# Small vectors moved ahead of the large loads, weight splits moved behind the last attention output, even scores in three f32r products

### What does this kernel compute?

```python
def sandwich_layer(x, ctx, c, c_ctx, mixer, ffn, last, w_mod, b_mod, g_pre_mix, ...):
    m_lat = jnp.split(jax.nn.silu(c)[:, None, :] @ w_mod + b_mod, N_MOD, axis=-1)
    m_ctx = jnp.split(jax.nn.silu(c_ctx) @ w_mod + b_mod, N_MOD, axis=-1)
    y_lat, y_ctx = mixer(modulate(x, g_pre_mix, m_lat[0], m_lat[1]),
                         modulate(ctx, g_pre_mix, m_ctx[0], m_ctx[1]), last)
    ...

def even_mixer(...):
    qa, ka, va, qb, kb, vb = project(h_lat)          # h @ w_in, heads of 64
    ...                                              # rotary on q and k
    # per head: scores = (q * 64**-0.5) @ k.T, softmax (B heads: window and sink), @ v
    y_lat = jnp.concatenate([o_a, o_b], axis=-1) @ w_out
```

### Which lines change?

The seven vectors of the even layer go out on SyncE's queue behind the constants and ahead of the tokens; the five of the odd layer go out on GpSimd's queue. TensorE does the first three modulation slots ahead of the first norm, and turns the odd layer's vectors later. The turned queries and keys are written as a high f32r part (ScalarE, ten copies) and a low part (VectorE, ten subtractions) into the idle weight buffers, and each score is three f32r products in place of one f32 product. Since these buffers are in use until the last scores, the first weight splits of the output projection move behind them: on ScalarE one at step 33 and two at step 35, on VectorE all three at step 35.

```diff
+        qk_hi, qk_lo = (w[:].rearrange("p a b -> p (a b)")[:, 0:10 * N].rearrange("p (i n) -> p i n", n=N) for w in (whi, wlo))
...
-                if plan["even"] and at in (pairs - 1, pairs, pairs + 3):
-                    split_to(WOUT0_S + min(at - pairs + 1, 2))
+                if plan["even"] and at in (pairs + 1, pairs + 3):
+                    split_to(WOUT0_S + at - pairs - 1)
+        def load_vectors(eng, layer, rows, loaded):
+            eng.dma_start(rows[0:48, :], a[f"{layer}_b_mod"].rearrange("o (r p) -> (o r) p", p=P)).then_inc(loaded, 16)
+            for i, g in enumerate(("pre_mix", "post_mix", "pre_ffn", "post_ffn")):
+                eng.dma_start(rows[48 + 8 * i:56 + 8 * i, :],
+                              a[f"{layer}_g_{g}"].rearrange("o (r p) -> (o r) p", p=P)).then_inc(loaded, 16)
...
             sp.dma_start(const[:], a["constants"]).then_inc(const_loaded, 16)
+            sp.dma_start(vrow0[80:88, :], a["c"].rearrange("o (r p) -> (o r) p", p=P)).then_inc(vec_loaded, 16)
+            sp.dma_start(vrow0[88:96, :], a["c_ctx"].rearrange("(r p) -> r p", p=P)).then_inc(vec_loaded, 16)
+            load_vectors(sp, "e", vrow0, vec_loaded)
             sp.dma_start(x_lat[:], a["x"].rearrange("o (t p) d -> p (o t) d", p=P)).then_inc(x_loaded, 16)
...
+            load_vectors(pool, "o", vrow1, misc_loaded)
             pool.dma_start(w_router[:], a["o_w_router"].rearrange("o (k p) e -> p (o k) e", p=P)).then_inc(misc_loaded, 16)
...
-                act.activation(qk_t[:, i, :], ps[:, TURN_BANKS[i], :], ACT.Copy,
+                act.activation(qk_hi[:, i, :], ps[:, TURN_BANKS[i], :], ACT.Copy,
                                scale=SCALE if i % 5 < 4 else 1.0).then_inc(qk["act"], 1)
-            for i in range(5):
+            for i in range(10):
                 turned_copy(i)
-            turned_copy(6)
-            turned_copy(8)
...
-                    if plan["even"] and at in (pairs - 1, pairs, pairs + 3):
-                        split_to(WOUT0_S + min(at - pairs + 1, 2))
+                    if plan["even"] and at == pairs + 3:
+                        split_to(WOUT0_S + 2)
...
-            for i in (5, 7, 9):
-                dve.wait_ge(qk["t"], i + 1)
-                dve.tensor_scalar(qk_t[:, i, :], ps[:, TURN_BANKS[i], :], SCALE if i % 5 < 4 else 1.0, None,
-                                  ALU.mult).then_inc(qk["dve"], 1)
+            for i in range(10):
+                dve.wait_ge(qk["act"], i + 1)
+                dve.scalar_tensor_tensor(qk_lo[:, i, :], ps[:, TURN_BANKS[i], :], SCALE if i % 5 < 4 else 1.0,
+                                         qk_hi[:, i, :].bitcast(F32), ALU.mult, ALU.subtract).then_inc(qk["dve"], 1)
...
+                parts = ((qk_hi, qk_hi), (qk_hi, qk_lo), (qk_lo, qk_hi)) if plan["even"] else ()
+                for x, (q, k) in enumerate(parts):
+                    for i in range(2):
+                        h = head_of(plan, at, i)
                         half, col, key0 = h // 4, 5 * (g % 2), 0 if t < LAT_TILES else SEQ
                         rows = slice(DH * half, DH * (half + 1))
-                        ins = pe.matmul(out, qk_t[rows, col + h % 4, t * P:(t + 1) * P], qk_t[rows, col + 4, key0:N],
-                                        start=True, stop=not masked)
...
+                        ins = pe.matmul(ps[:, 2 * (at % 2) + i, 0:nkeys(plan, g)], q[rows, col + h % 4, t * P:(t + 1) * P],
+                                        k[rows, col + 4, key0:N], start=x == 0, stop=x == 2 and not masked)
...
-            pe.wait_ge(vec_loaded, 16 * 12)
+            pe.wait_ge(vec_loaded, 16 * 7)
             pe.wait_ge(const_loaded, 16)
             pe.transpose(ps[:, 0, 0:96], vrow0[:], ident[0:96, 0:96]).then_inc(st["vt"], 1)
-            pe.transpose(ps[:, 0, 96:176], vrow1[:], ident[0:80, 0:80]).then_inc(st["vt"], 1)
             pe.wait_ge(st["silu_c"], 1)
-            pe.wait_ge(st["vec"], 2)
-
+            pe.wait_ge(st["vec"], 1)
+            pe.wait_ge(mods["cond"], 1)
+            mod_rows(0, 0, range(3))
+            pe.wait_ge(misc_loaded, 16 * 9)
+            pe.transpose(ps[:, 1, 0:80], vrow1[:], ident[0:80, 0:80]).then_inc(st["vt"], 1)
             norm0_banks = (2, 4, 6, 2)
             norm(norms[0], 3, norm0_banks, f_tmp)
-            pe.wait_ge(mods["cond"], 1)
-            mod_rows(0, 0, range(KD))
+            mod_rows(0, 0, range(3, KD))
+            pe.wait_ge(st["vec"], 2)
             mod_turn(0, 0)
...
             pe.wait_ge(qk["act"], 3)
+            pe.wait_ge(qk["dve"], 3)
             for i in range(7, 10):
                 turn_heads(i)
             mod_rows(1, 7, range(6, KD))
             mod_turn(1, 7)
-            pe.wait_ge(qk["act"], 7)
-            pe.wait_ge(qk["dve"], 3)
+            pe.wait_ge(qk["act"], 10)
+            pe.wait_ge(qk["dve"], 10)
```

More of the change, by code:

```diff
@@ L737, in swiglu_all @@
                 hi(first + 3 * chunks + 1, item_turns)
[L740 to L747, removed]
+            act.wait_ge(st["vt"], 1)
             act.activation(silu_c[:], ps[:, 0, 80:96].rearrange("p (j k) -> p k j", j=2), ACT.Silu).then_inc(st["silu_c"], 1)
@@ L1124, in _ @@
             dve.tensor_copy(vt[:, 0, :], ps[:, 0, 0:80]).then_inc(st["vec"], 1)
-            dve.tensor_copy(vt[:, 1, :], ps[:, 0, 96:176]).then_inc(st["vec"], 1)
-            dve.wait_ge(st["vec"], 2)
             scale, modulate, split = norm_parts(norms[0], range(TILES), 0, 0, f_tmp, f_mod, (2, 4, 6, 2))
@@ L1129, in _ @@
                 scale(i)
+            dve.wait_ge(st["vt"], 2)
+            dve.tensor_copy(vt[:, 1, :], ps[:, 1, 0:80]).then_inc(st["vec"], 1)
+            dve.wait_ge(st["vec"], 2)
             mod_take(0, 0)
@@ L1140, in _ @@
                 split_to(WIN0_S + 1 + (i > 0))
-            dve.wait_ge(misc_loaded, 64)
+            dve.wait_ge(misc_loaded, 16 * 9)
             by_pair = sink_row[:].rearrange("p (i c) -> p c i", i=2)
@@ L1605, in scores @@
                 masked = plan["even"] and g % 2 == 1 and t < LAT_TILES
[L1606 to L1609, removed]
+                parts = ((qk_hi, qk_hi), (qk_hi, qk_lo), (qk_lo, qk_hi)) if plan["even"] else ()
+                for x, (q, k) in enumerate(parts):
+                    for i in range(2):
+                        h = head_of(plan, at, i)
                         half, col, key0 = h // 4, 5 * (g % 2), 0 if t < LAT_TILES else SEQ
                         rows = slice(DH * half, DH * (half + 1))
-                        ins = pe.matmul(out, qk_t[rows, col + h % 4, t * P:(t + 1) * P], qk_t[rows, col + 4, key0:N],
-                                        start=True, stop=not masked)
-                    else:
-                        h += 8 * (g % 2)
+                        ins = pe.matmul(ps[:, 2 * (at % 2) + i, 0:nkeys(plan, g)], q[rows, col + h % 4, t * P:(t + 1) * P],
+                                        k[rows, col + 4, key0:N], start=x == 0, stop=x == 2 and not masked)
+                if not plan["even"]:
+                    for i in range(2):
+                        out = ps[:, 2 * (at % 2) + i, 0:nkeys(plan, g)]
+                        h = head_of(plan, at, i) + 8 * (g % 2)
                         rows = slice(DH * (h % 2), DH * (h % 2 + 1))
@@ L1830, in _ @@
                 ins.then_inc(h_norm["turned"], 1)
-            pe.wait_ge(misc_loaded, 64)
+            pe.wait_ge(misc_loaded, 16 * 9)
             for i in range(2):
```

### What does the profiler show before the change?

One profiled execution on the slowest core, in us unless ns is written; L12 is line 12 of the kernel. 1 busy time (PEld: TensorE's weight loads), 2 busy tenths in 40 slices (PEclk: granted clock), 3 DMA queues, 4 the chain that ended last, 5 costly groups with the idle time before them and its releaser, 6 DMA issues.

```text
span 1926.9 us, 25805 instructions
## 1 busy us (share of the span) xinstructions
PE 1833.7 (95%) x9288; PEld 1463.3 (76%) x9288; DVE 1341.7 (70%) x1131; ACT 1096.5 (57%) x1037; POOL 83.8 (4%) x113
## 2 busy tenths in 40 slices
PE   4999989999999999978799999999999999999997
PEld 2856568788778888757688888888888888888875
DVE  2565547544654463374688888888888888888877
ACT  3234535443544352343477777777777777777765
POOL 2010003100000000120100000000000000000100
PEclk8999999999999999999899999999999999999999
DMA  9356888955466544223499999999999999999993
GB/s 354 139 204 234 310 215 272 329 194 178 150 197 191 180 152 139 58 56 120 163 382 371 381 382 364 388 376 378 377 366 388 368 387 376 366 388 356 387 359 147
DMA packets 261793, 535.82 MB, mean 278 GB/s; under 512 B 34176, under 2 KB 79408, under 8 KB 261728
## 3 DMA queue, kind: packets, MB, share of 16 engines
q1 hardware_dynamic: 253264, 506.96, 73.8%
q0 software_dynamic: 8176, 27.91, 4.3%
q10 hardware_dynamic: 288, 0.09, 0.0%
HBM read 511.82 MB, written 23.07 MB: 278 GB/s over the span
## 4 chain that ended last, share of the span: by engine, by line
PE 89%; DVE 5%; ACT 2%; issue 2%; DMA 2%; SPq 0%; ACTq 0%; POOL 0%; DVEq 0%
PE ps L1433 26%; PE ps L1435 26%; PE ps L1434 26%; PE ps L1451 2%; PE ps L1636 1%; PE ps L1655 1%; PE ps L1612 1%; PE ps L1894 1%; DVE wlo L935 1%; DMA raw<-in_e_w_mod 1%; PE ps L1470 1%; DVE neg_max L1069 1%; PE ps L1670 1%; DMA o_bias<-bias_scratch 1%; ACT whi L650 0%
## 5 line engine op out<-in xcount | busy, mean ns | idle before, releaser
L935 DVE TENSOR_TENSOR wlo<-raw,whi 128x2048 fp32r<-128x2048 f32 x428 | 978.3, 2291 | 308.7 <-ACT whi L650 307.8
L650 ACT ACTIVATE whi<-raw 128x2048 fp32r<-128x2048 f32 x428 | 819.5, 1918 | 372.5 <-PE ps L1435 366.9
L1433 PE MATMUL ps<-whi,hh 128*128 128x512 f32 x1504 | 596.7, 397 | 14.3 <-DVE wlo L935 7.0
L1435 PE MATMUL ps<-wlo,hh 128*128 128x512 f32 x1504 | 589.2, 392 | 0.0
L1434 PE MATMUL ps<-whi,hl 128*128 128x512 f32 x1504 | 588.7, 391 | 0.0
L1433 PEld LDWEIGHTS ps<-whi,hh 128*128 128x128 f32 x1504 | 284.2, 189 | 73.4 <-DVE wlo L935 7.7
L1435 PEld LDWEIGHTS ps<-wlo,hh 128*128 128x128 f32 x1504 | 284.0, 189 | 60.0
L1434 PEld LDWEIGHTS ps<-whi,hl 128*128 128x128 f32 x1504 | 284.6, 189 | 56.7
L1433 PE MATMUL ps<-whi,m_hth 128*128 128x512 f32 x448 | 177.6, 396 | 1.9 <-DVE m_htl L1365 1.9
L1435 PE MATMUL ps<-wlo,m_hth 128*128 128x512 f32 x448 | 177.7, 397 | 0.0
L1434 PE MATMUL ps<-whi,m_htl 128*128 128x512 f32 x448 | 177.7, 397 | 0.0
(11 more groups left out here) (236 smaller groups left out, 1487.7 us busy)
## 6 DMA issues: line engine op xcount, KB each, us to landing
raw<-in_o_w_gate SPq DMA_DIRECT2D x224, 512.0 KB, 5.3
raw<-in_o_w_up SPq DMA_DIRECT2D x224, 512.0 KB, 5.7
raw<-in_o_w_down SPq DMA_DIRECT2D x224, 512.0 KB, 5.1
raw<-in_e_w_mod SPq DMA_DIRECT2D x48, 512.0 KB, 9.0
raw<-in_o_w_mod SPq DMA_DIRECT2D x48, 512.0 KB, 6.2
raw<-in_e_w_gate SPq DMA_DIRECT2D x44, 512.0 KB, 4.0
raw<-in_e_w_up SPq DMA_DIRECT2D x44, 512.0 KB, 5.0
raw<-in_e_w_down SPq DMA_DIRECT2D x44, 512.0 KB, 4.4
```

Of the source, the lines that this page charges most:

```text
L650: act.activation(whi[:, n % SPLIT, :], raw[:, s % RAW, :], ACT.Copy).then_inc(hi_ready, 1)
L935: dve.tensor_tensor(wlo[:, n % SPLIT, :], raw[:, s % RAW, :], whi[:, n % SPLIT, :].bitcast(F32), ALU.subtract).then_inc(lo_ready, 1)
L1433: pe.matmul(out, lh, rh, start=start, stop=False)
L1435: return pe.matmul(out, lh, rl, start=False, stop=stop)
```

### How long did it take before?

| What | us |
|---|---|
| median of the timed runs | 1928.17 |
| the profiled execution's own time | 1928.64 |
| its span | 1926.9 |
| TensorE busy in the span | 1833.7 |
| 0 to 45 us: TensorE busy; all transfers | 17.06; 352 GB/s, DMA share 0.98 |
| 127 to 250 us (attention): TensorE busy | 120.16 of 123.00 |
| 250 to 300 us: TensorE busy | 45.65 of 50.00 |
| first matmul of the even output projection starts at | 262.71 |

### What was predicted before the run?

Transfers were taken to bound the start, TensorE attention (busy 120.16 of 123.00 us) and the rest. Terms +1.4 (start) + 1 (copies) - 5 (scores) - 3 (end of attention) = -5.6 us gave 1922.5 us, range 1916 to 1933.

### Did it help?

The edit hardly moved the run time (-0.37%).

The changed kernel takes 1920.26 us (median of six, 1919.12 to 1923.76) against 1926.98 us for the kernel before (1924.73 to 1928.38): a ratio of 0.9963, 95% interval [0.9952, 0.9975], 6.7 us faster.

The account below looks back on a forecast made before the run.

Parts of the forecast that it names:

- The start: Kernel start: sooner vectors shorten nothing; their seven issues delay tokens and weights 2.9 us, half regained: about 1.4 us lost.
- The copies: Between projection and attention: VectorE's ten low parts replace three copies, the last comes later than scores start: 1 us lost.
- The scores: Attention: overlapping 64-row f32r heads shorten score pairs by about 7.5 us; after waits, 5 us won.
- waits for maxima and exponentials: Attention: these waits may take 2.5 us of the 7.5 us saved by shorter score pairs.
- The strongest rival: Attention: f32r matmuls on 64 rows do not overlap, 7 us lost, about 1934 us; chance of slower overall 0.23.
- The end of attention: Attention's end: with the splits moved, gates are copied and the output projection starts about 3 us earlier.
- The rest keeps it: After the output projection starts: the rest of the kernel follows TensorE and keeps the gain.

### Why was the prediction right in its sum, and which terms were mis-sized?

**The cause.** Two independent gains, less a small loss. Moving the weight splits behind the last attention output, alone, shortened the stretch from the first score to the output projection by 3.93 us; putting only the scores and their copies back to f32 in the changed kernel lengthened it by 3.21 us. Together that is 7.14 us, and the traces before and after differ there by 7.15 (135.25 and 128.10 us). The stretch repeats from trace to trace: 131.32 and 131.31 us in the two kernels with the splits moved and f32 scores, 128.10, 128.25 and 128.05 in the three with the splits moved and three products; 135.25 rests on one trace. Against the gains stand 1.05 us at the start and 0.43 us of extra copies: +1.05 + 0.43 - 3.93 - 3.21 = -5.66 us, and the mark at the output projection moved by -5.67. The timed medians differ by 6.7 us, with an interval of some 5 to 9 us.

The prediction's sum was -5.6 us and its time 1922.5; measured was 1920.26. That the sum came out is luck: 0.35 us less than said were lost at the start and 0.57 less by the copies, 1.79 less were won by the scores and 0.93 more at the end of attention, and these four errors cancel.

**The start: the right outcome from an incomplete reading.** It was said that vectors that come sooner shorten nothing, because the chain waits for the last modulation slots and not for vectors, and that 1.4 us would be lost. The chain of the kernel before does wait for vectors: 7.19 us, up to 14.16, and behind them the norm and TensorE's work on the first slots, from 24.14 us; only then is the last slots' transfer issued, by 26.52 us. In the changed kernel the vectors were used at 9.10 us, the first three slots went ahead of the norm, and the transfer of the last slots was issued by 21.95 us, 4.6 us sooner. Still the last slot came 0.91 us later, since it landed 13.19 us after its issue in place of 7.71, with all transfers at some 400 GB/s in either kernel. So the transfers bound the start once the vectors were out of the way, and the outcome was as said. The input projection came 1.05 us later; over three traces of either start it is 1.8 us.

**The copies: the wrong wait.** The last low part of the queries and keys was to hold back the scores by 1 us. It ended at 128.31 us (122.25 + 6.06), before the scores began at 128.94, so it held back nothing. What did was nearer the front: in the program the last three turns of heads wait for the third low part, which still reads the PSUM banks that they write. It ended at about 124.1 us, and they began at 124.28, 1.8 us after the turns before them. Some of that was covered by a wait for modulation weights that stood there before (until 125.09); the stretch from input projection to scores grew by 0.43 us (82.58 to 83.01), and with the scores and copies put back to f32 it was 82.52.

**The scores: right mechanism, wrong size.** Two 64-row f32r matmuls do run at once: two of 512 columns every 0.23 us, as far apart as single ones in the projection. The Trainium skill, TensorEngine Tiling (Array Packing), Key Properties, says that different tiles can execute weight loads and matmuls in parallel; the trace agrees, with that 0.23 us. But a pair was put at about 0.8 us with 512 keys and at half of that with 256 (0.43 in the sum), 7.5 us won; it measures 0.90 and 0.56. The two sizes give 1.33 ns a key, down from 1.68, and a fixed part of about 0.2 us, the same as before the change; the prediction gave the fixed part 0.1 us, and with 256 keys half of that. So the pairs save 16 x 0.16 + 16 x 0.07 = 3.7 us, not 7.5. And the 2.5 us that waits for maxima and exponentials were to take were too many: with 3.21 us kept, about 0.5 us is missing, and where it went was not followed. The strongest rival, no overlap and 1934 us, did not happen.

**The end of attention: right place, under-sized.** About 3 us were expected, because the outputs wait behind a low split of 2.29 us and the high splits ahead of it; 3.93 came, with the splits moved alone. Of these the wait for the output behind the low split was only 0.97 us. A high split of 1.91 us ahead of the last modulation copy held back that copy, and TensorE behind it, by 1.82 us. The remaining 1.14 us were not in the sum: TensorE, idle for 2.71 us there, ran slower after it. The four turns of the modulation row that followed took 1.12 us, and 0.66 with the splits moved, where the wait is 0.92 us; the next four transposes took 1.06 and 0.60. The granted clock of this work was 0.50 and 1.00.

**The rest keeps it: right.** The offset is -5.67 us at the output projection and -5.7 at the odd layer's first biased scores.

### What carries over to other kernels?

Work that is only needed later (here the splits of the next weights) does not belong in front of the last steps of a pipeline, even where its engine looks idle there: look for what stands behind it in the same engine's queue, and move it behind the last output. Before you bring small transfers forward, look which transfer ends the wait: here the large ones already ran at some 400 GB/s, and putting seven small ones ahead of them cost 1 to 2 us. Read the chain back past its last wait, too: an earlier one may be what set the time of that transfer's issue. When a fixed cost per group of matmuls is left unchanged, fit it from two sizes before you scale the whole by the number of passes.

### What was not expected of the hardware?

With the three products of one head written before those of the other, TensorE still ran the two heads side by side: a pair kept its 0.9 us, and the stretch from the first score to the output projection took 128.25 us against 128.10 with the heads alternating. In this case, then, matmuls on one 64-row half passed earlier ones in the program that were on the other half; how far ahead that reaches was not tried.

After an idle wait of 2.71 us at the end of attention, TensorE's work up to the gate matmuls took 4.52 us, at a granted clock that began at 0.50; after one of 0.92 us the same work took 3.38, at 1.00. So in this execution the longer wait cost 1.14 us beyond its length. Only one trace has this wait at this place; whether the clock falls after it each time is not shown.
